# Layer one's q and k: two matmuls a step instead of three, and one VectorE sum in place of ScalarE's copy

## What was changed

The ten chunks of q and k become kind W and go to DVE: per tile two matmuls, and one `tensor_reduce` that adds pairs 256 columns apart and writes qT or kT. A chunk of two pieces now takes two banks, of one piece one bank, and the rotation changes with it:

| chunk | banks before | banks now | now waits for |
|---|---|---|---|
| kA0, qA0 | 1; 2 | 2, 3; 0, 1 | -; f |
| vA | 0, 1 | 2, 3 | kA0 |
| kA1, qA1 | 2; 3 | 0, 1; 2, 3 | qA0; vA |
| kB0, qB0 | 0; 1 | 0, 1; 2, 3 | kA1; qA1 |
| vB | 2, 3 | 0, 1 | kB0 |
| kB10, qB10 | 0; 1 | 2; 3 | qB0; qB0 |
| kB11, qB11 | 2; 3 | 0; 1 | vB; vB |
| out1 (first, second half) | 0, 1; 2, 3 | 0, 1; 2, 3 | kB11, qB11; kB10, qB10 |

From up01 on the banks are as before, and ORDER is the same list.

```diff
     def feat(name, c0, s, half):
-        add(f"{name}{half}", "F", 2, "X", k8, "act", ("copy_feat", name[0], s, 2 * half, 2),
+        add(f"{name}{half}", "W", 2, "X", k8, "dve", ("sum_feat", name[0], s, 2 * half, 2),
...
-            add(f"{name}B1{unit - 2}", "F", 1, "X", k8, "act", ("copy_feat", name, 1, unit, 1),
+            add(f"{name}B1{unit - 2}", "W", 1, "X", k8, "dve", ("sum_feat", name, 1, unit, 1),
...
-        w = width[ch["kind"]]
+        w = ch["n"] if ch["kind"] == "W" else width[ch["kind"]]
...
-                if kind == "copy_feat":
-                    _, which, s, first, units = e
-                    dst = (qT if which == "q" else kT)[s][:, first:first + units, :]
-                    nc.scalar.activation(dst, acc[:, b0, 0:units * S].rearrange("p (a s) -> p a s", a=units), ACT.Copy)\
-                        .then_inc(evac_act, 1)
...
+                elif kind == "sum_feat":
+                    _, which, s, first, units = e
+                    dst = (qT if which == "q" else kT)[s][:, first:first + units, :]
+                    halves = acc[:, b0:b0 + units, :].rearrange("p a (x s) -> p a s x", x=2)
+                    nc.vector.tensor_reduce(dst, halves, AX_X, ALU.add).then_inc(evac_dve, 1)
```

More of the change, by code:

```diff
@@ L176, in chunks @@
     add("out3", "B", 8, "S", k8, "dve", ("norm", 3), ("w_out_odd", k8, None), at=2)
-    width = dict(F=1, W=2, A=2, B=4, Q1=4, Q2=4)
+    width = dict(F=1, A=2, B=4, Q1=4, Q2=4)
     at, held, n_act, n_dve, u = 0, [None] * 4, 0, 0, 0
     for c, ch in enumerate(out):
-        w = width[ch["kind"]]
+        w = ch["n"] if ch["kind"] == "W" else width[ch["kind"]]
         if ch.get("in_job"):
@@ L988, in mm @@
                 elif i == 0 and part == 0:
-                    chunk_waits(pe, c, range(b0, b0 + (2 if kind in ("A", "W") else 1)))
+                    chunk_waits(pe, c, range(b0, b0 + (2 if kind == "A" else ch["n"] if kind == "W" else 1)))
                 if u == 1 and part == 0:
@@ L1334, in evac @@
                     return
-                if kind in ("rope", "norm"):
+                if kind in ("rope", "norm", "sum_feat"):
                     return
@@ L1342, in evac @@
                     after_waits(act, ch)
-                if kind == "copy_feat":
-                    _, which, s, first, units = e
-                    dst = (qT if which == "q" else kT)[s][:, first:first + units, :]
-                    nc.scalar.activation(dst, acc[:, b0, 0:units * S].rearrange("p (a s) -> p a s", a=units), ACT.Copy)\
-                        .then_inc(evac_act, 1)
-                elif kind == "up_tok":
+                if kind == "up_tok":
                     nc.scalar.activation(rot[:, :, :], acc[:, b0:b0 + 2, :], ACT.Copy).then_inc(evac_act, 1)
```

## What the kernel has to compute

```python
proj = x @ w_in
q_a, k_a, v_a, f_a, q_b, k_b, v_b = jnp.split(proj, SPLITS, axis=-1)
log_f = jax.nn.log_sigmoid((f_a + b_forget).astype(jnp.float32)).transpose(0, 2, 1)
y_a = forgetting_attention(split_heads(q_a, N_HEADS_A), split_heads(k_a, N_HEADS_A),
                           split_heads(v_a, N_HEADS_A), log_f)
y_b = chunked_band_attention(split_heads(q_b, N_HEADS_B), split_heads(k_b, N_HEADS_B),
                             split_heads(v_b, N_HEADS_B), rel_bias)
return jnp.concatenate([y_a, y_b], axis=1).transpose(0, 2, 1, 3).reshape(b, s, D_MIX) @ w_out
```

## Baseline

| | us |
|---|---|
| Median of three runs (lowest to highest) | 742.98 (742.56 to 743.75) |
| The profiled execution | 743.13 |
| Its span, first to last instruction | 741.3 |
| PE busy in the span | 729.9 (98%) |
| DVE busy | 546.6 (74%) |
| ACT busy | 395.7 (53%) |

### Its profile

One profiled execution on the slowest core, in us unless ns is written; L12 is line 12 of the kernel. 1 busy time (PEld: TensorE's weight loads), 2 busy tenths in 40 slices (PEclk: granted clock), 3 DMA queues, 4 the chain that ended last, 5 costly groups with the idle time before them and its releaser, 6 DMA issues.

```text
span 741.3 us, 11927 instructions
## 1 busy us (share of the span) xinstructions
PE 729.9 (98%) x4436; PEld 637.6 (86%) x4436; DVE 546.6 (74%) x953; ACT 395.7 (53%) x646; POOL 44.6 (6%) x57
## 2 busy tenths in 40 slices
PE   8999999999999999999999999999999999999995
PEld 7898877888888888789999888988888879999884
DVE  4766677799999855768776558966674587879665
ACT  5576671787777665067544544343444424555640
POOL 0000001021111200100000000000000010000002
PEclk9999999999999999999999999999999999999998
DMA  8864372567565596255445443553576616544512
GB/s 297 283 241 142 117 245 94 171 198 243 191 196 165 171 326 215 94 193 193 140 155 175 145 137 114 191 182 132 178 280 195 220 43 233 166 134 151 200 34 80
DMA packets 37193, 130.87 MB, mean 177 GB/s; under 512 B 4296, under 2 KB 4688, under 8 KB 37008
## 3 DMA queue, kind: packets, MB, share of 16 engines
q1 hardware_dynamic: 35136, 124.04, 49.6%
q0 software_dynamic: 1552, 5.51, 2.4%
q10 hardware_dynamic: 448, 0.56, 0.2%
HBM read 129.03 MB, written 1.06 MB: 175 GB/s over the span
## 4 chain that ended last, share of the span: by engine, by line
PE 92%; DMA 3%; DVE 2%; ACT 1%; issue 1%; DVEq 0%; SPq 0%; POOL 0%; POOLq 0%; ACTq 0%
PE acc L955 23%; PE acc L957 22%; PE acc L956 22%; PE acc L1012 10%; PE acc L1013 5%; PE acc L1120 2%; PE acc L1140 2%; PE acc L1110 1%; PE acc L1159 1%; PE acc L1077 1%; DMA raw<-in_w 1%; PE acc L1172 1%; DMA ryb<-cum 1%; DVE w_lo L1514 1%; DMA res<-in_x 1%
## 5 line engine op out<-in xcount | busy, mean ns | idle before, releaser
L1514 DVE TENSOR_TENSOR w_lo<-raw,w_hi 128x1024 fp32r<-128x1024 f32 (+1 forms) x218 | 260.0, 1212 | 69.1 <-ACT w_hi L1303 66.5
L1303 ACT ACTIVATE w_hi<-raw 128x1024 fp32r<-128x1024 f32 (+1 forms) x218 | 223.9, 1046 | 75.1 <-PE acc L957 61.3
L955 PE MATMUL acc<-X,w_hi 128*128 128x256 f32 (+1 forms) x520 | 149.8, 288 | 0.0
L957 PE MATMUL acc<-X,w_lo 128*128 128x256 f32 (+1 forms) x520 | 147.1, 283 | 0.0
L956 PE MATMUL acc<-X,w_hi 128*128 128x256 f32 (+1 forms) x520 | 147.0, 283 | 0.0
L1012 PE MATMUL acc<-X,w_hi 128*128 128x512 f32 x320 | 111.2, 392 | 0.0
L955 PE MATMUL acc<-w_hi,S_hi 128*128 128x512 f32 x256 | 101.3, 396 | 0.0
L955 PEld LDWEIGHTS acc<-X,w_hi 128*128 128x128 f32 (+1 forms) x520 | 98.8, 190 | 2.4 <-issue 1.7
L956 PE MATMUL acc<-w_lo,S_hi 128*128 128x512 f32 x256 | 99.8, 390 | 0.0
L957 PE MATMUL acc<-w_hi,S_lo 128*128 128x512 f32 x256 | 99.8, 390 | 0.0
L956 PEld LDWEIGHTS acc<-X,w_hi 128*128 128x128 f32 (+1 forms) x520 | 98.8, 190 | 0.5
(11 more groups left out here) (224 smaller groups left out, 973.9 us busy)
## 6 DMA issues: line engine op xcount, KB each, us to landing
raw<-in_w SPq DMA_DIRECT2D x227, 512.0 KB, 4.2
gate<-in_ln_gain POOLq DMA_DIRECT2D x4, 512.0 KB, 4.1
gate<-in_ln_bias POOLq DMA_DIRECT2D x4, 512.0 KB, 5.3
raw<-in_w SPq DMA_DIRECT2D x4, 256.0 KB, 3.3
gate<-in_bias SPq DMA_DIRECT2D x1, 1024.0 KB, 7.8
out<-res SPq DMA_DIRECT2D x4, 256.0 KB, 2.1
res<-in_x SPq DMA_DIRECT2D x3, 256.0 KB, 5.0
rot<-cum POOLq DMA_DIRECT2D x1, 512.0 KB, 4.5
```

The costliest lines, as they stand in the source:

```text
L955: nc.tensor.matmul(out, a_hi, b_hi, start=start, stop=False)
L957: return nc.tensor.matmul(out, a_lo, b_hi, start=False, stop=stop)
L1303: nc.scalar.activation(home(u, "hi")[:, 0:n], raw[:, u % RAW, 0:n], ACT.Copy).then_inc(hi_done, 1)
L1514: nc.vector.tensor_tensor(home(u, "lo")[:, 0:n], raw[:, u % RAW, 0:n], home(u, "hi")[:, 0:n].bitcast(F32), ALU.subtract).then_inc(lo_done, 1)
```

## Measured

Change in run time: +0.28%.

The changed kernel takes **744.75 us** (median of 20 runs, 743.41 to 748.05), the kernel before 742.98 beside it (20 runs, 741.53 to 744.05). The ratio is 1.0028, with a 95% interval from 1.0018 to 1.0037: slower by 0.28%, some 2 us. A second comparison, with twelve more runs, gave 1.0028 again (1.0015 to 1.0041). The prediction was 744.3, in a range from 743.1 to 745.8.

The account below looks back on a forecast made before the run. Layer one's projections were taken as bound by the pitch of PE's matmuls. Against 1.55 us saved stood stalls at three places, net +1.3, taking the median from 742.98 to 744.3 us, range 743.1 to 745.8.

Parts of the forecast that it names:

- The merged step: On PE in q and k units: one 512- and one 256-column matmul replace three of 256, saving 0.0125 us a step.
- my sign: What the changed profile was to show: steps of 0.347 us in units 13 to 16.
- saves little: Rival on PE's merged steps: only 0.057 us a unit saved gives 744.5, nothing saved 745.0; chance 0.10.
- The sums: Ten new DVE sums cost what they read: six at 1.22 us, four at 0.68, together 10 us of DVE.
- The dearer: Rival: DVE's sum over pairs costs more than its reads; 745.5 us at 1.5 times, 746.8 at twice; chance 0.18.
- the cheaper sum: Rival: DVE's sum costs by what it writes, giving 743.1 us; chance 0.10.
- Place one, vA: vA's first matmul waits for kA0's sum behind two splits on DVE: stall 0.68 us, PE 0.33 later than before.
- Place two, the first transposes: kA1's sum delays DVE's normalizations; second transposes come 0.29 us later, and everything saved or lost earlier is forgotten.
- Place three, out1: out1's first matmul waits for qB11's sum on DVE: stall 1.8 us, start 1.26 us later than before.
- Behind out1: Nothing changes after out1's start and PE waits for nothing, so the 1.26 us stay to the end.
- The sum: Whole kernel: 1.55 us saved against the stalls, net +1.3; median 744.25, rounded to 744.3.
- the stalls are covered: Rival: PE's three waits cost nothing and 1.6 us remain saved, giving 741.4 us; chance 0.10.

Follow-up runs that it names:

- products alone: Changed kernel with ACT copying each bank's left half, no DVE sums, low-X part of q and k left out, forget gate in bank 2: 742.29 us, ratio 0.9989 to before.
- out1's banks: Changed kernel with only the forget gate's bank moved from 0 to 2, so later banks rotate by two: 743.39 us, ratio 0.9997 to the kernel before.
- kA1 late: Changed kernel with kA1's sum moved in DVE's queue behind the four normalizations instead of ahead of the first: 744.91 us, ratio 1.0020 to the kernel before.
- both: Changed kernel with the forget gate in bank 2 and kA1's sum behind the four normalizations: 743.01 us, ratio 0.9999 to the kernel before.
- both and qB11: Changed kernel with forget gate in bank 2, kA1's sum behind the normalizations, qB11's sum ahead of piece 28's low part: 742.82 us, ratio 0.9998 to before.
- three sums twice: Changed kernel with the sums of kA1, kB11 and qB11 each done twice in a row on DVE: 749.36 us, ratio 1.0081 to the kernel before.

## Review

### Why the prediction was right, and where its sum was not

- **The merged step.** This is the mis-sized term. I took 0.0125 us a step from the later rows of the up stage and set the earlier ones aside as an exception. They are two paces of one step: against 0.360 us, 0.3467 saves 0.0133 and 0.3533 saves 0.0067. From the second transposes to out1 the merged steps mostly run at the longer one; in the 19 steps of units 14 to 16 from 56.69 on it is 0.3533, in the changed kernel as in the other ten profiles with merged steps, where my sign had asked for 0.347. There the products alone save 0.46, by 8.5 units of eight steps 0.0068 a step, where I had 0.0125 and, in all, 0.85. The rival "saves little", 0.057 a unit, had the size. The Trainium skill's rule that I cited (TensorE: Matmul & The Clock Gate, "Back-to-back issue gap"), which the page gives for an isolated matmul, is too small here at either pace: two products in 0.3467 us are 26.7 ns over their columns' 320 ns at 2.4 GHz, some 13 ns each, where it gives 2.5.
- **The sums.** 1.22 and 0.68 predicted from the rows of what they read, 1.215 and 0.687 measured. The dearer and the cheaper sum are out.
- **Place one, vA.** PE was to stand 0.33 later than before. From the start of the 28 steps it does: 10.40 us to vA against 10.07.
- **Place two, the first transposes.** The second transposes were to come 0.29 later; behind hi(13) they come 0.28 later. Moving the one sum takes that back and more: 9.00 instead of 9.76 where PE waits. That what was saved ahead of them is forgotten is shown by the products alone. What I had not asked is what that chain hangs on. I took hi(13) to come as before; it hangs on when the weights land, and differs by up to 0.9 us between executions of one kernel (24.26, 25.03, 25.17 in the changed one; 23.70, 24.05 with out1's banks moved, whose queues are the same up to there; 23.97, 23.66 before). So the first transposes' wait, 0.6 in the prediction, was 0.5, 1.3 and 1.4.
- **Place three, out1.** A stall of 1.8 was predicted, and 1.73 is what goes when its cause is taken away. The mechanism, the rotation of banks and the queue of DVE, is shown by the experiment on the bank.
- **Behind out1.** Nothing was to change: +0.07, and the rest is equal to 0.04.
- **The sum.** +1.26 was predicted. The fixed stretches give 0.28 + 1.26 + 0.07 = 1.61, and the difference of 0.35 is about the smaller saving (0.85 - 0.46 = 0.39). The runs give 2.1. The half microsecond that is left lies within what the times to hi(13) spread by, and in the profiles those of the changed kernel are the longer; with two profiles of before and three of the changed kernel it stays open whether some of that is the change's. Five other kernels have the changed one's work up to hi(13) (out1's banks, kA1 late, both, both and qB11, three sums twice); with them the ratio stands -0.3 to +0.4 us off the stretches, 0.15 above on average, so they don't show a half microsecond of the change's own. The rival "the stalls are covered" is out.
- **The chances.** I had given "the same" (within 0.2%) 0.42 and "slower" 0.48, because the line ran through my own range. The result is on the slower side of it, with the interval reaching down to 1.0018. Chances as even as these are neither borne out nor refuted by one result.

### What to carry to other kernels

An evacuation that moves to a busier engine is priced by its place in that engine's queue: 2.6 us of DVE's time at three places cost 3.9, 7.4 us at seven others 1.6. When a chunk changes its width, look at which chunk's banks the next ones get, since one bank's number decided whether the change cost 2 us or nothing that the runs can tell. And what is saved ahead of a wait for another engine's chain is worth nothing: find the last such wait, and count only what lies behind it. The reverse holds too: a chain made shorter is worth only as much as PE had waited for it, as the late sum of kA1 showed.

### What the runs showed of the hardware

- One merged step (512 and 256 columns) has two paces at the same granted clock of 1.00, 0.3467 and 0.3533 us. An uninterrupted run keeps one; the 302 steps of the up stage had the longer one in 2 of 13 profiles, at 2.0 us, of which the next stage took back 0.3. Which one a run takes differed between executions of one kernel there and in the 28 steps of kA0 and qA0; two stretches of 18 steps in layer one had the longer one in all 11 profiles with merged steps. What sets it stays open.
- A wait of 1.80 us (2.08 from product to product) and one of 3.02 (3.29) were followed by some 3 us at a granted clock of 0.50, which cost 1.3 us behind out1; a wait of 1.56 (1.84 from product to product) was not. So a stall can cost more than its own length.
- The start of a kernel of this kind lies up to 2 us apart between executions, partly by when PE's first products go from 0.21 to 0.11 us apart.
- A sum over pairs that lie 256 words apart in PSUM costs DVE 1.215 us for 1024 elements read and 0.687 for 512, the same as an ordinary instruction that reads as many.
